# Two waits a piece instead of one: products of the rounded weights first, products of their rest after

**Profile.** The page is one execution under the profiler, slowest core; times in us unless marked ns, Lnnn a source line. Parts: engine busy times, 40 slices in busy tenths (PEclk is TensorE's granted clock), DMA queues, the critical chain, the costliest instruction groups (busy, mean ns, idle before and its releaser), DMA issues.

```text
span 1953.9 us, 25627 instructions
## 1 busy us (share of the span) xinstructions
PE 1846.2 (94%) x8932; PEld 1542.8 (79%) x8932; DVE 1561.2 (80%) x1884; ACT 1079.1 (55%) x1252; POOL 96.5 (5%) x133
## 2 busy tenths in 40 slices
PE   5899988899999989998999999999999999999997
PEld 4688877788887878897788787887878878788775
DVE  7985778767677746566699898998989989899896
ACT  3312132322223233224587888878888788887875
POOL 0000002000000010001000000000000000000100
PEclk9999999899999999999799999999999999999998
DMA  7421233355554423126499999999999999999993
GB/s 307 171 97 67 91 140 119 111 191 196 202 185 172 157 81 108 65 78 252 163 386 365 368 374 355 386 363 371 370 359 385 363 369 375 357 381 368 382 383 135
DMA packets 76384, 495.55 MB, mean 254 GB/s; under 512 B 8608, under 2 KB 8864, under 8 KB 22688
## 3 DMA queue, kind: packets, MB, share of 16 engines
q1 hardware_dynamic: 61488, 439.65, 58.5%
q0 software_dynamic: 14832, 55.06, 8.0%
HBM read 486.80 MB, written 7.86 MB: 253 GB/s over the span
## 4 chain that ended last, share of the span: by engine, by line
PE 83%; DVE 8%; issue 3%; ACT 3%; DMA 1%; POOL 1%; ACTq 0%; DVEq 0%; SPq 0%; POOLq 0%
PE bank L1356 19%; PE bank L1358 19%; PE bank L1357 18%; PE bank L1767 5%; PE bank L1770 5%; PE bank L1768 5%; PE bank L1498 4%; DVE w_lo L799 1%; DVE spill L881 1%; PE bank L1728 1%; ACT w_hi L542 1%; DVE arena L808 1%; DVE arena L881 1%; DVE w_lo L808 1%; PE bank L1364 1%
## 5 line engine op out<-in xcount | busy, mean ns | idle before, releaser
L808 DVE TENSOR_TENSOR w_lo<-raw,w_hi 128x1024 fp32r<-128x1024 f32 x452 | 547.5, 1232 | 74.3 <-ACT w_hi L542 57.2
L542 ACT ACTIVATE w_hi<-raw 128x1024 fp32r<-128x1024 f32 x452 | 473.2, 1062 | 99.3 <-PE bank L1358 77.0
L1356 PE MATMUL bank<-w_hi,u_hi 128*128 128x512 f32 x1008 | 403.2, 400 | 12.1 <-DVE w_lo L808 8.9
L1358 PE MATMUL bank<-w_hi,u_lo 128*128 128x512 f32 x1008 | 394.0, 391 | 0.0
L1357 PE MATMUL bank<-w_lo,u_hi 128*128 128x512 f32 x1008 | 393.1, 390 | 0.0
L1356 PE MATMUL bank<-u_hi,w_hi 128*128 128x512 f32 (+1 forms) x912 | 349.4, 383 | 28.1 <-DVE w_lo L799 15.4
L1357 PE MATMUL bank<-u_lo,w_hi 128*128 128x512 f32 (+1 forms) x912 | 344.9, 378 | 0.0
L1358 PE MATMUL bank<-u_hi,w_lo 128*128 128x512 f32 (+1 forms) x912 | 344.5, 378 | 0.0
L808 DVE TENSOR_TENSOR w_lo<-arena,w_hi 128x1024 fp32r<-128x1024 f32 x224 | 271.5, 1222 | 11.8
L542 ACT ACTIVATE w_hi<-arena 128x1024 fp32r<-128x1024 f32 x224 | 236.1, 1061 | 54.7 <-PE bank L1770 54.7
L529 ACT ACTIVATE w_hi<-raw 128x1024 fp32r<-128x1024 f32 x130 | 136.2, 1055 | 198.0 <-PE bank L1358 176.4
(11 more groups left out here) (182 smaller groups left out, 1705.4 us busy)
## 6 DMA issues: line engine op xcount, KB each, us to landing
raw<-in_ms SPq DMA_DIRECT2D x226, 1024.0 KB, 7.1
arena<-in_ms SPq DMA_DIRECT2D x112, 1024.0 KB, 7.1
raw<-in_ws SPq DMA_DIRECT2D x68, 1024.0 KB, 4.9
raw<-in_ada_t POOLq DMA_DIRECT2D x72, 512.0 KB, 3.8
arena<-in_ada_t SPq DMA_DIRECT2D x6, 1024.0 KB, 20.8
arena<-in_ada_t POOLq DMA_DIRECT2D x8, 512.0 KB, 6.4
h<-in_xt SPq DMA_DIRECT2D x2, 1024.0 KB, 9.0
y_rows<-arena POOLq DMA_DIRECT2D x4, 512.0 KB, 8.2
```

The costliest lines, as they stand in the source:

```text
L542: nc.scalar.activation(w_hi[:, (S0["moe"] + s) % NS, :], half_of(m_slot(n % NRM), s % 2, 0), ACT.Copy).then_inc(hi_done, 1)
L808: return nc.vector.tensor_tensor(out, a, b, op)
L1356: mm(out, lh, rh, start=start, stop=False)
L1358: return mm(out, ll, rh, start=False, stop=stop)
```

**Timings so far.**

| | us |
|---|---|
| time, median of 3 executions (1954.01 to 1959.0) | 1955.29 |
| time of the profiled execution | 1955.67 |
| its span | 1953.9 |
| PE busy | 1846.2 (94%) |
| VectorE busy | 1561.2 (80%) |
| ScalarE busy | 1079.1 (55%) |
| PE busy in 1200 to 1500 us (experts) | 295.72 of 300 |
| DMA share and rate there | 0.95, 372 GB/s |
| chain that ended last: PE / VectorE / issue / ScalarE / DMA | 83% / 8% / 3% / 3% / 1% |

**Reference program.**

```python
for l in range(DEPTH):                                  # DEPTH = 2
    z = jnp.concatenate([u_ctx, u_lat], axis=1) @ w_in[l]          # 1024 x 3072
    a_ctx, a_lat = hgrn_mixer(...)                      # gated recurrence, 4 heads
    p_lat = pool_mixer(pool_latent(pv_lat), ...)
    y_lat = jnp.concatenate([a_lat, p_lat], axis=-1) @ w_out[l]    # 1024 x 1024
    ...
    if l % 2 == 0:
        y = (silu(v @ wg) * (v @ wu)) @ wd              # 1024 x 2816, twice, and back
    else:
        for e in range(N_EXPERTS):                      # 8 experts, top 2
            out += combine[..., e:e+1] * (silu(v @ wg[e]) * (v @ wu[e])) @ wd[e]   # 1024 x 3584
```

**Modification.** Every place that takes a piece waits for `hi_done` first, makes all products of the piece that read `w_hi`, then waits for `lo_done` and makes those that read `w_lo`. The products are the same in number and shape; their order within a piece and the number of waits change. `block_pair`, the last three pieces of the dense layer, and the last piece of the very first stage keep one wait for both. In diff form, cut to the core:

```diff
             def take_sub():
...
-                pe.wait_ge(lo_done, j + 1)
+                pe.wait_ge(hi_done, j + 1)
                 return j
+
+            def hi2(out, lh, rh, rl, start):
+
+                mm(out, lh, rh, start=start, stop=False)
+                mm(out, lh, rl, start=False, stop=False)
...
             def block_fm(bank, c0):
...
                 for kt in range(KT):
-                    mm3_(bank[:, c0:], wh[:, kt], wl[:, kt], kt, c0)
-                last[0].then_inc(sub_used, 1)
+                    hi2(bank[:, c0:], wh[:, kt], u_hi[:, kt, c0:], u_lo[:, kt, c0:], kt == 0)
+                pe.wait_ge(lo_done, j + 1)
+                for kt in range(KT):
+                    ins = mm(bank[:, c0:], wl[:, kt], u_hi[:, kt, c0:], start=False, stop=kt == KT - 1)
+                ins.then_inc(sub_used, 1)
...
                         for half in range(2):
-                            pe.wait_ge(lo_done, it * MOE_S + (S_M + s + 1))
+                            pe.wait_ge(hi_done, it * MOE_S + (S_M + s + 1))
                             wh, wl = wsub(S_M + s)
                             if kind == "d":
...
+                                for x in (lh, ll):
+                                    for nb in range(2):
+                                        mm(B[6 + nb][:], x, wh[:, nb * 512:(nb + 1) * 512], start=first and x is lh, stop=False)
+                                pe.wait_ge(lo_done, it * MOE_S + (S_M + s + 1))
                                 for nb in range(2):
-                                    cc = slice(nb * 512, (nb + 1) * 512)
-                                    mm(B[6 + nb][:], lh, wh[:, cc], start=first, stop=False)
-                                    mm(B[6 + nb][:], lh, wl[:, cc], start=False, stop=False)
-                                for nb in range(2):
-                                    ins = mm(B[6 + nb][:], ll, wh[:, nb * 512:(nb + 1) * 512], start=False, stop=final)
+                                    ins = mm(B[6 + nb][:], lh, wl[:, nb * 512:(nb + 1) * 512], start=False, stop=final)
                             else:
                                 bank = B[2 * (c % 2) + (kind == "u")]
+                                k0 = 4 * b + 2 * half
                                 for kk in range(2):
-                                    kt = 4 * b + 2 * half + kk
-                                    ins = mm3(bank[:], xg_hi[:, kt, :], xg_lo[:, kt, :], wh[:, kk * 512:(kk + 1) * 512],
-                                              wl[:, kk * 512:(kk + 1) * 512], kt == 0, kt == KT - 1)
+                                    for x in (xg_hi, xg_lo):
+                                        mm(bank[:], x[:, k0 + kk, :], wh[:, kk * 512:(kk + 1) * 512],
+                                           start=k0 + kk == 0 and x is xg_hi, stop=False)
+                                pe.wait_ge(lo_done, it * MOE_S + (S_M + s + 1))
+                                for kk in range(2):
+                                    ins = mm(bank[:], xg_hi[:, k0 + kk, :], wl[:, kk * 512:(kk + 1) * 512], start=False,
+                                             stop=k0 + kk == KT - 1)
                             ins.then_inc(sub_used, 1)
```

More of the change, by code:

```diff
@@ L1393, in token_major @@
                 wh, wl = (w.rearrange("p (k n) -> p k n", k=2) for w in wsub(j))
[L1394 to L1398, removed]
+                for part in range(2):
+                    if part:
+                        pe.wait_ge(lo_done, j + 1)
+                    for kk in range(2):
+                        kt = 2 * k + kk
+                        for c in chunks:
+                            t = slice(c * 128, (c + 1) * 128)
+                            if part:
+                                ins = mm(B[2 + c][:], u_hi[:, kt, t], wl[:, kk], start=False, stop=kt == KT - 1)
+                            else:
+                                mm(B[2 + c][:], u_hi[:, kt, t], wh[:, kk], start=kt == 0, stop=False)
+                                mm(B[2 + c][:], u_lo[:, kt, t], wh[:, kk], start=False, stop=False)
                 ins.then_inc(sub_used, 1)
@@ L1423, in first_blocks @@
                 block_pair(banks, j, 0, range(KT), lambda kt: pe.wait_ge(u_ready, KT * n + kt + 1))
-            last = [None]
-            def mm3_(out, wh, wl, kt, c0):
-                last[0] = mm3(out, wh, wl, u_hi[:, kt, c0:], u_lo[:, kt, c0:], kt == 0, kt == KT - 1)
             def mixer(l):
@@ L1467, in mixer @@
                         pe.wait_ge(u_ready, kt + 1)
+                        if kt < KT - 1:
+                            for b in range(2 * HEADS):
+                                bank = B[2 + b] if b < HEADS else SB[b - HEADS]
+                                hi2(bank[:], wh[:, b], u_hi[:, kt, :], u_lo[:, kt, :], kt == 0)
+                        pe.wait_ge(lo_done, j + 1)
                         for b in range(2 * HEADS):
                             bank = B[2 + b] if b < HEADS else SB[b - HEADS]
-                            ins = mm3(bank[:], wh[:, b], wl[:, b], u_hi[:, kt, :], u_lo[:, kt, :], kt == 0, kt == KT - 1)
+                            if kt == KT - 1:
+                                hi2(bank[:], wh[:, b], u_hi[:, kt, :], u_lo[:, kt, :], False)
+                            ins = mm(bank[:], wl[:, b], u_hi[:, kt, :], start=False, stop=kt == KT - 1)
                             if kt == KT - 1 and b < 2 * HEADS - 1:
@@ L1629, in _ @@
                 for d in range(KT):
-                    dd = slice(d * 128, (d + 1) * 128)
-                    ins = mm3(B[d][:], wh[:, dd], wl[:, dd], u_hi[:, f % KT, :], u_lo[:, f % KT, :], f == 0, False)
+                    hi2(B[d][:], wh[:, d * 128:(d + 1) * 128], u_hi[:, f % KT, :], u_lo[:, f % KT, :], f == 0)
+                pe.wait_ge(lo_done, j + 1)
+                for d in range(KT):
+                    ins = mm(B[d][:], wl[:, d * 128:(d + 1) * 128], u_hi[:, f % KT, :], start=False, stop=False)
                 ins.then_inc(sub_used, 1)
@@ L1635, in _ @@
             pe.wait_ge(hs_lo, 22)
+            pe.wait_ge(lo_done, js[-1] + 1)
             for d in range(KT):
```

**Predicted.** The prediction took PE to bound the kernel in the experts. Eight experts at 7.3 us, perhaps 1 us of restarts and perhaps 0.5 us in layer one were summed as 1955.3 - 8 = 1947.3 us, range 1942 to 1955.

**Effect.** New time over old: 0.9961, so close to no change.

| | before | changed |
|---|---|---|
| time, median of 9 executions each, in us | 1957.65 (1951.56 to 1960.21) | 1950.2 (1945.61 to 1951.34) |
| profiled execution, us | 1955.67 | 1950.45 |
| its span | 1953.9 | 1948.6 |
| PE busy | 1846.2 | 1847.4 |
| granted clock of PE, mean | 0.975 | 0.974 |

The ratio is 0.9961, with an interval of 0.9949 to 0.9973: 7.6 us faster (5.3 to 10.0). PE is busy about as long as before (1.2 us more) and the number of instructions is the same, 25627: what went is idle time.

What follows compares the result with a forecast made beforehand.

Steps and rivals of the forecast that it cites:

- 0.9 us an expert, and not the sum of both waits: At each expert's start, piece 7 ends four products earlier: 0.9 us an expert, though PE waits there twice.
- The two short stands: At an expert's second late piece, PE stands briefly for the rounded half and again for the rest; no size given.
- the 16 waits: PE's waits for the rest of the weights in the experts, twice in each: 8.9 us in all, 7.3 us to gain.
- slow restarts: In the experts, PE's slow restarts after its waits would go too: perhaps 1 us.
- the 0.5 us hoped for outside the loop: Layer one's output projection may give 0.5 us.
- Nothing to be had outside the experts: Almost nothing outside the experts: the scans and dense layer have no such waits, only the order of products changes.
- PE's waits in the first stage: The chain there runs through VectorE, then the next weights' load (5.39 us), which PE doesn't release: almost nothing to gain.
- The way to the other side: One more wait per piece in the expert loop, 672 at 0.02 us: 13 us, ending near 1961 us; slower had chance 0.14.
- the transfers, at 0.95 of their share: Transfers, at 0.95 of their share, could also cut the gain; no size given.

**Why the prediction was right.**

Forecast: 1947.3 us, 8 us below the time of before then known (1955.3), in a range of 1942 to 1955. Measured: 1950.2 us, and 7.6 us below before. The 2.9 us between forecast and time are mostly the starting point: the three executions known then had a median of 1955.3 us, the nine now have 1957.65.

**The main cause** is the start of each expert in the expert loop, where PE waited for the rest of the weights at two of the expert's 84 pieces, numbers 4 and 7 counted from 0. There ScalarE is late: it copies the output rows, loads its table twice (1.28 us each) and makes a silu before it can round piece 7, and VectorE needs 1.24 us more for the rest. ScalarE in the timeline of before, from the copy to piece 7:

```profile
1439.45 1.27 ACT L779 ACTIVATE arena<-bank,arena 128x512 f32<-128x512 f32 x2 [0.45 <-PE bank L1770]
...
1441.69 1.28 ACT L542 ACT_TABLE_LOAD   x1
...
1445.95 1.28 ACT L764 ACT_TABLE_LOAD   x1
...
1447.25 0.60 ACT L764 ACTIVATE arena<-bank 128x512 f32<-128x512 f32 x1
1447.74 1.05 ACT L542 ACTIVATE w_hi<-raw 128x1024 fp32r<-128x1024 f32 x1
```

From the copy's start to the rounding of piece 7 it takes 8.29 us, in the changed kernel too (1439.29 to 1447.58): the change doesn't shorten this chain, but what PE has to do behind it. Before, all six products of piece 7 came after the landing of the rest; now two do. The period, the time from one expert to the next, fell from 122.07 to 121.15 us. With the change in the expert loop alone the kernel was as fast (ratio 0.9958, 0.9942 to 0.9974) as with all of it (0.9961), and with the change everywhere else it stayed where it was (0.9998, 0.9984 to 1.0012).

**0.9 us an expert, and not the sum of both waits.** The prediction said that piece 7 hangs on ScalarE's chain, so that what PE gains at piece 4 is stood out at piece 7, and that the piece ends four products, 0.9 us, earlier. This held. With piece 7 put back to one wait, ahead of all its products, the whole gain was gone (ratio 1.0; period 122.07; one wait of 1.25 us instead of two of 0.65 and 0.38). With the second wait at piece 7 alone the period fell by 0.67 us. With it everywhere in the loop it fell by 0.92 us. The two short stands that the prediction expected at piece 7 are in the trace, 0.19 and 0.23 us; by the starts of the products the two stands before were 0.81 and 0.54 us, and the difference is 0.93 us.

**Eight times the same: mis-sized in its parts.** The prediction took the 16 waits as two in each of eight experts, 7.3 us, and added 1 us for slow restarts; with the 0.5 us hoped for outside the loop that is 8.8 us, where its sum took 8. The restarts didn't go away in a full period: PE stops twice in the changed kernel too, and the first product behind such a stop is followed after 0.34 us instead of 0.23 (1448.68 to 1449.02), much as before (0.33 us, 1450.11 to 1450.44). And the experts are not alike. The first has no output rows before it and waited once, 0.18 us at piece 7. The last has, beside its two, a long wait of 1.68 us that has another cause: GpSimd adds up gathered rows while VectorE writes a rest. The timeline of before:

```profile
1854.26 6.41 POOL L1299 TENSOR_TENSOR arena<-arena 128x1024 f32<-128x1024 f32 x2 [13.96 <-DMA arena<-y_rows]
1855.21 7.68 DVE L808 TENSOR_TENSOR w_lo<-raw,w_hi 128x1024 fp32r<-128x1024 f32 x3
...
1861.81 0.50 PE L1356 MATMUL bank<-w_hi,u_hi 128*128 128x512 f32 x1 [1.68 <-DVE w_lo L808]
```

Three pieces take VectorE 7.68 us here; elsewhere in the loop three take 3.50. In the changed kernel this wait is 0.95 us, in front of the two products of the rest. The sum by the profiles is 0.48 us up to the second expert's piece 7, 5.51 us in the six periods that follow, and 2.01 us in the rest of the loop; the last holds some 0.9 us of the last expert's piece 7 and about 1.1 us of this wait, since the kernel without the split at piece 7 gained 1.1 us there and nowhere else. Together 8.0 us, as the sum had it. That the parts' errors cancelled is luck.

**Nothing to be had outside the experts: right for the time, too simple for the first stage.** The prediction said that PE's waits in the first stage don't count, as the chain there goes through VectorE and a load of weights. No gain came from there, with the change everywhere but in the experts, but PE's earlier end did something: in both profiles with the change in the first stage PE idled 2.8 to 2.9 us while it waited for ScalarE, and its granted clock was 0.57 to 0.60 from 92 to 96 us. In the four without it PE idled at most 1.3 us there and the clock was 1.00. The scan began at 98.8 to 98.9 us instead of 97.5 to 97.9. That step of the argument missed a cost. The interval of the time is wider than that cost, so its part in the total stays open; that the longer idling is what lowered the clock is read from these six profiles and wasn't tested by itself. The 0.5 us hoped for in layer one's output projection didn't show either: PE's waits from 700 to 950 us are the same in both kernels.

**The way to the other side** was 672 more waits at 0.02 us, 13 us. With the new order and an additional wait in all pieces but one of each expert the period was that of before to 0.01 us, so a wait whose semaphore is already past costs nothing that shows here. Nor did the transfers, at 0.95 of their share from 1200 to 1500 us in both kernels, hold the loop back: PE waited for none of them there.

**What to carry to other kernels.**

When an operand comes in two parts from two engines in turn, let the consumer begin with the part that comes first: the piece that hangs on the producers' chain ends earlier by the products moved ahead of the second landing, and where nothing was late it cost nothing in the loop. Before counting waits, find the one that a chain outside the consumer pins: waits ahead of it are worth nothing alone, and only together with it add to its gain. And look at what an engine does with time won where it can't go on: in the first stage here it only idled longer, and its clock was lower right after.

**What the runs showed of the hardware.**

- PE's clock was lower after an idle stretch of 2.77 and 2.92 us (granted 0.57 and 0.60 from 92 to 96 us) and not after 1.23 and 1.30 us (1.00) at the same place. In such a stretch products of 512 columns begin every 0.43 us, at the lower level of 1.2 GHz, against 0.23 us at 2.4 GHz. The Trainium skill, page "TensorE: Matmul & The Clock Gate", section "What's actually happening", has the same two levels and calls the lower one the default that activity releases; its section "Wait — 56ns, not 53.3ns?" gives 426.7 ns from start to start at 512 columns in the lower state, which the trace meets. But the clock also fell to 0.50 for 4 us inside stretches in which PE was busy throughout (108 to 112 us in the changed kernel, 204 to 208 us in that of before), where the last gap ahead was 0.78 us.
- VectorE's subtraction of two operands in SBUF took up to 3.41 us instead of 1.23 while GpSimd added two tiles in SBUF. The Trainium skill, page "GPSIMD Engine Reference", section "1. Specifications", says that GpSimd shares its SBUF interfaces with VectorE, with contention for instructions that have two inputs in SBUF. The trace agrees in kind, as `w_lo = raw - w_hi` has two inputs in SBUF; that the shared interface is the cause was not isolated here.
- A new wait on an already passed semaphore, against a register's value, in the middle of a stream of products, left no gap: 0.23 us from product to product with and without it.
